# Feed-forward layers by one level of Strassen's algorithm in a two-block transformer kernel

## What was changed

A feed-forward layer now has two phases: all hidden tiles first, kept on chip, and then all down products. Both phases take their operands in 2 x 2 blocks and form seven block products where eight stood.

In phase: the first four tiles are done as before. The others are done in pairs. A job is two units of weights (two inner tiles), seven products of four matmuls each with 128 columns, written to a region of two PSUM banks. The sums of weight blocks that five of the products need are made on chip from the ring, four 128x512 operations a job, on VectorE for even jobs and on GpSimd for odd jobs. The sums of the tokens' blocks are made once a layer. The seven products are joined by a copy on ScalarE and by VectorE: for each job three 128x256 operations and one 128x128. There are 14 jobs in a layer of the first block, and 18 in each of the four others (two to a pair of tiles): 2 x 14 + 4 x 18 = 100.

Down phase: each pair of units (two hidden tiles) has seven matmuls with 512 columns into seven accumulators, PSUM banks 0 to 6. VectorE makes its four 128x512 sums of weights, GpSimd its four 128x128 sums of hidden tiles. There are 2 x 16 + 4 x 11 = 76 such pairs. The last four pairs are run product by product, and VectorE joins the seven accumulators to the four that the border reads: the first half of the tokens after products 1, 6, 5, 2 and 3, the second half after product 4, which is the last.

The loops over tiles are unrolled, and the order of the units in memory follows the new order of use.

```diff
-LEAD, TAIL = {False: 4, True: 3}, 5
+LEAD, TAIL, HELD = 4, 4, 4
...
+        self.regions = flat(self.psum[:, :, :]).rearrange("p (r s c) -> p r s c", r=4, s=8)
+        self.h_sums = flat(self.sq).rearrange("p (s k c) -> p s k c", s=4, k=4)
+        self.x_sums = flat(self.cat).rearrange("p (b s c) -> p b s c", b=HELD, s=4)
...
+    def shape(n):
+        gated = n >= 2
+        tiles, ins = FF2 if gated else FF1, 1 + gated
+        pairs = (tiles - LEAD) // 2
+        return gated, tiles, ins, pairs, pairs * ins, tiles // 2
+
...
+def in_sums(k, b, eng, fn, i, done):
+
+    s = b.sums[:, i % HELD, :, :]
+    if i >= HELD:
+        eng.wait_ge(k.job_done, fn.job0 + i - HELD + 1)
+    a11, a12, a21, a22 = unit_halves(k, eng, fn, i)
+    eng.tensor_tensor(s[:, 0, :], a21, a22, ALU.add)
+    eng.tensor_tensor(s[:, 2, :], a11, a21, ALU.subtract)
+    eng.drain()
+    eng.tensor_tensor(s[:, 1, :], s[:, 0, :], a11, ALU.subtract)
+    eng.drain()
+    eng.tensor_tensor(s[:, 3, :], a12, s[:, 1, :], ALU.subtract).then_inc(done, 1)
+
+
...
+def down_sums(k, b, eng, fn, p, done):
+
+    i = fn.jobs + p
+    s = b.sums[:, i % HELD, :, :]
+    eng.wait_ge(k.job_done, fn.job0 + i - HELD + 1)
+    b11, b12, b21, b22 = unit_halves(k, eng, fn, i)
+    eng.tensor_tensor(s[:, 0, :], b12, b11, ALU.subtract)
+    eng.tensor_tensor(s[:, 2, :], b22, b12, ALU.subtract)
+    eng.drain()
+    eng.tensor_tensor(s[:, 1, :], b22, s[:, 0, :], ALU.subtract)
+    eng.drain()
+    eng.tensor_tensor(s[:, 3, :], s[:, 1, :], b21, ALU.subtract).then_inc(done, 1)
+
+
...
+def pe_ffn(k, b, pe, w, fn, n_in, n_out, early, src, turn_out=True):
+
+    assert w.n["unit"] == fn.units, (w.n["unit"], fn.units)
+    low, high = half(0), half(1)
+
+    def lead_done(j, last):
+        if j % fn.ins == fn.ins - 1:
+            last.then_inc(k.pre_ready, 1)
+    pe_lead(k, pe, w, [k.bank(4 + f)[:, j, :] for f in range(LEAD) for j in range(fn.ins)], n_in, early, src, lead_done)
+
+    def block(out, weights, tokens):
+        for i in range(4):
+            last = pe.matmul(out, weights(i), tokens(i), start=(i == 0), stop=(i == 3), skip_group_check=True)
         return last
 
+    pe.wait_ge(k.tokens_summed, fn.n + 1)
+    hs = k.h_sums
+    for i in range(fn.jobs):
+        a, c = pe_take(k, pe, w, P), pe_take(k, pe, w, P)
+        if i == 2:
+            pe.wait_ge(k.hid_ready, fn.hid0 + LEAD)
+        if i >= HELD:
+            pe.wait_ge(k.joined, fn.joined(i - HELD))
+        out, s = k.regions[:, i % 4, :, :], b.sums[:, i % HELD, :, :].rearrange("p s (k c) -> p s k c", c=P)
+        first = pe.matmul(out[:, 0, :], a[:, 0, :], k.h[:, 0, low], start=True, stop=False, skip_group_check=True)
+        pe_hand_back(k, w, first)
+        for j in range(1, 4):
+            pe.matmul(out[:, 0, :], a[:, j, :], k.h[:, j, low], start=False, stop=(j == 3), skip_group_check=True)
+        block(out[:, 1, :], lambda j: a[:, 4 + j, :], lambda j: k.h[:, 4 + j, low])
+        pe.wait_ge(*fn.summed(k, i))
+        block(out[:, 6, :], lambda j: c[:, 4 + j, :], lambda j: hs[:, 3, j, :]).then_inc(k.freed, 2)
+        block(out[:, 2, :], lambda j: s[:, 1, j, :], lambda j: hs[:, 1, j, :])
+        block(out[:, 3, :], lambda j: s[:, 3, j, :], lambda j: k.h[:, 4 + j, high])
+        block(out[:, 4, :], lambda j: s[:, 0, j, :], lambda j: hs[:, 0, j, :])
+        block(out[:, 5, :], lambda j: s[:, 2, j, :], lambda j: hs[:, 2, j, :]).then_inc(k.job_done, 1)
+
+    units = {}
+
+    def take(p):
+        pe.wait_ge(*fn.summed(k, fn.jobs + p))
+        pe.wait_ge(k.hid_summed, fn.down0 + p + 1)
+        units[p] = pe_take(k, pe, w), pe_take(k, pe, w)
+
+    def part(name, p):
+
+        (a, c), s, x = units[p], b.sums[:, (fn.jobs + p) % HELD, :, :], k.x_sums[:, p % HELD, :, :]
+        f1, f2 = b.hid_all[:, 2 * p, :], b.hid_all[:, 2 * p + 1, :]
+        bank, lhs, rhs = {
+            1: (4, f1[:, low], a[:, 0:512]), 2: (0, f2[:, low], c[:, 0:512]), 3: (1, x[:, 3, :], c[:, 512:1024]),
+            4: (2, f2[:, high], s[:, 3, :]), 5: (6, x[:, 0, :], s[:, 0, :]), 6: (5, x[:, 1, :], s[:, 1, :]),
+            7: (3, x[:, 2, :], s[:, 2, :])}[name]
+        return pe.matmul(k.psum[:, bank, :], lhs, rhs, start=(p == 0), stop=(p == fn.downs - 1), skip_group_check=True)
+
+    pe.wait_ge(k.joined, fn.joined(fn.jobs - fn.ins - 1))
+    for p in range(2):
+        take(p)
+        for name in (1, 6, 5):
+            part(name, p)
+    pe.wait_ge(k.joined, fn.joined(fn.jobs - 1))
+    for p in range(2):
+        part(2, p)
+        part(3, p).then_inc(k.freed, 2)
+        part(7, p)
+        part(4, p).then_inc(k.job_done, 1)
+    for p in range(2, fn.downs - TAIL):
+        take(p)
+        part(1, p)
+        part(2, p)
+        part(3, p).then_inc(k.freed, 2)
+        part(6, p)
+        part(5, p)
+        part(7, p)
+        part(4, p).then_inc(k.job_done, 1)
+    last_pairs = range(fn.downs - TAIL, fn.downs)
+    for p in last_pairs:
+        take(p)
+        last = part(1, p)
+    last.then_inc(k.part_done, 1)
+    for name in (6, 5):
+        for p in last_pairs:
+            last = part(name, p)
+        last.then_inc(k.part_done, 1)
+    for p in last_pairs:
+        last = part(2, p)
+    last.then_inc(k.part_done, 1)
+    for p in last_pairs:
+        last = part(3, p)
+        if p < fn.downs - 1:
+            last.then_inc(k.freed, 2)
+    last.then_inc(k.part_done, 1)
+    for p in last_pairs:
+        last = part(7, p)
+        if p == last_pairs[0]:
+            last.then_inc(k.freed, 2)
+    last.then_inc(k.part_done, 1)
+    for p in last_pairs:
+        if p == fn.downs - 1 and turn_out:
             pe_turn_h(k, pe, n_out, 0, k.h_tok)
+        part(4, p).then_inc(k.job_done, 1)
+
+
+def act_ffn(k, b, act, fn, before_pairs=None):
+
+    for f in range(LEAD):
+        act.wait_ge(k.pre_ready, fn.lead0 + f + 1)
         if f >= 2:
+            act.wait_ge(k.hid_ready, fn.hid0 + f - 1)
+        act.activation(k.hid_act[:, f % 2, :], k.bank(4 + f)[:, 0, :], ACT.Silu if fn.gated else ACT.Relu).then_inc(
+            k.act_ready, 1)
+    if before_pairs is not None:
+        before_pairs()
+    for q in range(fn.pairs):
+        i = q * fn.ins
+        act.wait_ge(k.job_done, fn.job0 + i + fn.ins)
+        if q >= 2:
+            act.wait_ge(k.joined, fn.pair0 + q - 1)
+        act.activation(b.pre[q % 2][:, :, 7, :], k.regions[:, i % 4:i % 4 + fn.ins, 0, :], ACT.Copy).then_inc(
+            k.first_copied, 1)
+        if not fn.gated:
+            continue
+        act.wait_ge(k.joined, fn.pair0 + q + 1)
+        if q >= 1:
+            act.wait_ge(k.hid_ready, fn.hid0 + LEAD + 2 * (q - 1))
+        act.activation(k.silu[q % 2].rearrange("p (s c) -> p s c", c=P), b.pre[q % 2][:, 0, 0:4, :], ACT.Silu).then_inc(
+            k.silu_ready, 1)
+    act.wait_ge(k.part_done, 6 * fn.n + 1)
+    act.activation(k.copied, k.psum[:, 4, :], ACT.Copy).then_inc(k.part_copied, 1)
+
+
+def dve_ffn(k, b, dve, fn, n_in, before_pairs=None):
+    low, high = half(0), half(1)
+    b11, b12, b21, b22 = k.h[:, 0:4, low], k.h[:, 0:4, high], k.h[:, 4:8, low], k.h[:, 4:8, high]
+    hs = k.h_sums
+
+    dve.wait_ge(k.h_low, 2 * n_in + 2)
+    dve.drain()
+    dve.tensor_tensor(hs[:, 0, :, :], b12, b11, ALU.subtract)
+    dve.tensor_tensor(hs[:, 2, :, :], b22, b12, ALU.subtract)
+    dve.drain()
+    dve.tensor_tensor(hs[:, 1, :, :], b22, hs[:, 0, :, :], ALU.subtract)
+    dve.drain()
+    dve.tensor_tensor(hs[:, 3, :, :], hs[:, 1, :, :], b21, ALU.subtract).then_inc(k.tokens_summed, 1)
+    in_sums(k, b, dve, fn, 0, k.dve_summed)
+    for f in range(LEAD):
+        dve.wait_ge(k.act_ready, fn.lead0 + f + 1)
+        dve.tensor_tensor(b.hid_all[:, f, :], k.bank(4 + f)[:, int(fn.gated), :], k.hid_act[:, f % 2, :],
+                          ALU.mult).then_inc(k.hid_ready, 1)
+    in_sums(k, b, dve, fn, 2, k.dve_summed)
+    if before_pairs is not None:
+        before_pairs()
+
+    def join(q):
+
+        pre, i = b.pre[q % 2], q * fn.ins
+        dve.wait_ge(k.first_copied, fn.pair0 + q + 1)
+        for j in range(fn.ins):
+            got, c = k.regions[:, (i + j) % 4, :, :], pre[:, j, :, :]
+            dve.tensor_tensor(c[:, 0:5:4, :], bc(c[:, 7, :], 2), got[:, 1:3, :], ALU.add)
+        dve.drain()
+        for j in range(fn.ins):
+            got, c = k.regions[:, (i + j) % 4, :, :], pre[:, j, :, :]
+            dve.tensor_tensor(c[:, 5:7, :], bc(c[:, 4, :], 2), got[:, 4:6, :], ALU.add)
+        dve.drain()
+        for j in range(fn.ins):
+            got, c = k.regions[:, (i + j) % 4, :, :], pre[:, j, :, :]
+            dve.tensor_tensor(c[:, 1:4:2, :], c[:, 5:7, :], got[:, 3:5, :], ALU.add)
+            last = dve.tensor_tensor(c[:, 2, :], c[:, 6, :], got[:, 6, :], ALU.subtract)
+        last.then_inc(k.joined, 1)
+
+    down = 0
+    for q in range(fn.pairs):
+        pre, f = b.pre[q % 2], LEAD + 2 * q
+        out = b.hid_all[:, f:f + 2, :].rearrange("p n (h c) -> p (n h) c", c=P)
+        join(q)
```

(209 more changed lines are left out.)

## The computation

```python
y = jnp.square(jax.nn.relu(h @ mlp_w1[i])) @ mlp_w2[i]          # 1024 -> 4096 -> 1024, twice

def swiglu(h, w_gate, w_up, w_down):                             # 1024 -> 2816 -> 1024, four times
    return (jax.nn.silu(h @ w_gate) * (h @ w_up)) @ w_down
...
for l in range(DEPTH):
    h = rms_norm(x, ffn1_pre_g[l])
    x = x + FFN_RESID * rms_norm(
        swiglu(h, ffn1_w_gate[l], ffn1_w_up[l], ffn1_w_down[l]), ffn1_post_g[l])
    h = rms_norm(x, mix_pre_g[l])
    m = hybrid_mix(h, ...)
    x = x + rms_norm(m, mix_post_g[l])
    h = rms_norm(x, ffn2_pre_g[l])
    x = x + FFN_RESID * rms_norm(
        swiglu(h, ffn2_w_gate[l], ffn2_w_up[l], ffn2_w_down[l]), ffn2_post_g[l])
```

## The kernel as it stood

| | |
|---|---|
| time, median of 3 runs | 2155.99 us (2155.35 to 2159.62) |
| span of the profiled execution | 2154.4 us |
| TensorE matmul, busy | 2125.4 us (99%) |
| TensorE weight load, busy | 1554.9 us (72%) |
| VectorE, busy | 462.4 us (21%) |
| ScalarE, busy | 346.2 us (16%) |
| GpSimd, busy | 154.3 us (7%) |
| HBM read | 302.23 MB, 141 GB/s over the span |
| chain that ended last | TensorE 96%, VectorE 2%, ScalarE 1% |

### Profiler output for the unedited kernel

One profiled execution on the slowest core, in us unless ns is written; L12 is line 12 of the kernel. 1 busy time (PEld: TensorE's weight loads), 2 busy tenths in 40 slices (PEclk: granted clock), 3 DMA queues, 4 the chain that ended last, 5 costly groups with the idle time before them and its releaser, 6 DMA issues.

```text
span 2154.4 us, 25011 instructions
## 1 busy us (share of the span) xinstructions
PE 2125.4 (99%) x9640; PEld 1554.9 (72%) x9640; DVE 462.4 (21%) x1053; ACT 346.2 (16%) x794; POOL 154.3 (7%) x161
## 2 busy tenths in 40 slices
PE   8999999999999999999999999999999999999998
PEld 6876666668766666777778867777777778777776
DVE  4344000124520002100026530000200027430001
ACT  2232000012310001200024410000100025310001
POOL 0000100000120001000003500000000005300000
PEclk9999999999999999999999989999999999999999
DMA  7422544443154444544444125444744444034443
GB/s 307 132 69 91 183 151 151 149 145 118 40 194 151 153 152 140 163 150 156 150 135 155 40 79 172 152 153 137 236 154 150 153 146 138 11 118 165 154 148 117
DMA packets 82882, 304.75 MB, mean 141 GB/s; under 512 B 9264, under 2 KB 9392, under 8 KB 82416
## 3 DMA queue, kind: packets, MB, share of 16 engines
q1 hardware_dynamic: 80496, 294.93, 41.4%
q0 software_dynamic: 2304, 8.65, 1.1%
HBM read 302.23 MB, written 1.05 MB: 141 GB/s over the span
## 4 chain that ended last, share of the span: by engine, by line
PE 96%; DVE 2%; ACT 1%; DMA 0%; issue 0%; DVEq 0%; POOL 0%; ACTq 0%; SPq 0%
PE psum L249 42%; PE psum L381 24%; PE psum L648 7%; PE psum L1590 6%; PE psum L2139 4%; PE psum L322 4%; PE psum L309 3%; PE psum L333 2%; PE psum L1449 1%; PE psum L290 1%; PE psum L2514 1%; PE psum L1527 0%; DMA ring<-in_weights 0%; DVE h L1184 0%; DVE tmp L1184 0%
## 5 line engine op out<-in xcount | busy, mean ns | idle before, releaser
L249 PE MATMUL psum<-h,ring 128*128 128x256 f32 x4192 | 930.3, 380 | 7.1 <-DMA ring<-in_weights 7.1
L249 PEld LDWEIGHTS psum<-h,ring 128*128 128x128 f32 x4192 | 798.8, 191 | 165.5 <-issue 64.3
L381 PE MATMUL psum<-ring,hid 128*128 128x512 f32 x816 | 366.9, 593 | 0.0
L381 PEld LDWEIGHTS psum<-ring,hid 128*128 128x128 f32 x816 | 155.3, 190 | 151.4 <-issue 146.2
L434 ACT ACTIVATE hid_act<-psum 128x256 f32<-128x256 f32 x152 | 58.2, 383 | 1140.8 <-PE psum L249 1086.3
L451 DVE TENSOR_TENSOR hid<-psum,hid_act 128x256 f32<-128x256 f32 x102 | 43.3, 425 | 879.6 <-ACT hid_act L434 879.6
L381 PE MATMUL psum<-ring,space 128*128 128x512 f32 x400 | 175.5, 593 | 0.0
L381 PEld LDWEIGHTS psum<-ring,space 128*128 128x128 f32 x400 | 75.3, 190 | 85.2 <-issue 83.1
L309 PEld LDWEIGHTS psum<-h,ring 128*128 128x128 f32 x704 | 80.5, 192 | 4.1 <-issue 2.9
L309 PE MATMUL psum<-h,ring 128*128 128x128 f32 x704 | 81.7, 276 | 0.0
L322 PE MATMUL psum<-h,ring 128*128 128x128 f32 x704 | 80.1, 275 | 0.0
(11 more groups left out here) (353 smaller groups left out, 1400.0 us busy)
## 6 DMA issues: line engine op xcount, KB each, us to landing
ring<-in_weights SPq DMA_DIRECT2D x552, 512.0 KB, 3.4
space<-in_rows POOLq DMA_DIRECT2D x8, 512.0 KB, 8.9
space<-in_gains POOLq DMA_DIRECT2D x6, 512.0 KB, 4.5
const<-in_consts SPq DMA_DIRECT2D x1, 1493.0 KB, 11.2
h<-in_x SPq DMA_DIRECT2D x1, 1024.0 KB, 5.0
x<-in_x_tok SPq DMA_DIRECT2D x1, 1024.0 KB, 15.8
out<-x SPq DMA_DIRECT2D x2, 512.0 KB, 2.7
space<-in_params POOLq DMA_DIRECT2D x2, 509.5 KB, 8.4
```

The source lines that it names most:

```text
L249: last = pe.matmul(out, unit[:, i, :], rhs[:, i, :], start=(i == 0), stop=(i == KD - 1), skip_group_check=True)
L381: last = pe.matmul(k.psum[:, 2 * tt + b, :], hidden_tile(k, held, f, tiles, gated)[:, half(tt)], unit[:, b * 512:b * 512 + 512], start=(f ...
```

## Forecast, written ahead of the run

The prediction took TensorE, busy 99% of the span, as the bound: 2156 us, less 131 us of removed matmul work, plus about 25 us of added waits, gives 2050 us, range 2030 to 2088.

## Timing with the edit

Change in run time: -4.6%.

The changed kernel took 2059.0 us (median of 4 runs, 2054.3 to 2065.2) against 2157.2 us for the kernel before beside it. The ratio is 0.9543, 95% interval 0.9522 to 0.9563: 98 us faster. The forecast of 2050 us was 9 us low and within its range.

A forecast was written before the change was run, and what follows sets the result against it.

The forecast's parts named there:

- 66 us from 100 jobs: In phase: a job takes 6.25 us against 6.91 us for a pair of in-units, saving 0.66 us each.
- 65 us from 76 down pairs: Down phase: one of eight down matmuls, 0.858 us each, goes in each of 76 pairs.
- The feeders: Gated pair of tiles: VectorE 7.5 us with drains, 10 to 12 if slowed, GpSimd 5.2, under TensorE's 12.5 us.
- The borders: Joins before scaling: 2 us of stall in three gated layers, near nothing in the first block's two, 1 us at the end.
- The last four pairs: End of down phase: last weight sums (3 to 5 us) against three matmuls (2.6 us), costing 0.5 to 2.5 us in six layers.
- 25 us of losses: Whole kernel: time added on the path by borders, last four pairs and odd waits, about 25 us in all.
- odd waits at the phases' changes: Where phases change: unspecified waits, given no size of their own, included in the about 25 us added.
- the slowdown: VectorE's weight sums: 0.69 us each, but the same shape seen at 1.21 us, perhaps when GpSimd ran beside it.

## Afterwards

### Why the prediction was right

**The main cause: TensorE does seven block products where it did eight.** The forecast took TensorE for the bound, and it was: it was busy for 99% of the span before and 98% after. With an unused eighth product put back in every job and every down pair, and all else as changed, the kernel took 2201.6 us (one run) against 2059.0 us: 142.6 us hang on those products. That kernel is 44 us slower than the kernel before, so the whole gain comes from the products left out, and the rest of the change taken together costs. About 24 us of the 44 us come from matmuls with 128 columns where 256 stood: with eight products a job of the in phase took 7.14 us against 6.91 us for its two units before. The forecast counted 66 us from 100 jobs and 65 us from 76 down pairs. A job was forecast at 6.25 us and took 6.25 us; a down pair went from 6.87 to 6.01 us.

**The feeders keep up, though not by the forecast's terms.** The forecast gave VectorE 7.5 us for a gated pair of tiles, or 10 to 12 us if its operations should slow down beside GpSimd's, of 12.5 us. VectorE was busy for 7.5 us, and GpSimd for 6.1 us instead of 5.2 us. That the 7.5 us agree is chance: the forecast had four weight sums at 0.69 us, 2.8 us, and 0.8 us of drains, whereas the sums took 4.3 us in the pair read (two of the four slowed down, to 1.20 and 1.75 us) and drains are not counted as busy. No job waited once the phase ran. With all weight sums of the in phase on VectorE the jobs still took 6.25 us each and the kernel 2055.2 us.

**The borders.** Forecast: 2 us in each of three gated layers while the first half of the tokens is joined and scaled, and 1 us at the end, 7 us in all. Measured: 1.5 us, 1.7 us and 1.5 us there, and 0.5 us more than before at the second half of the tokens in two of them; with 0.7 us for the join at the kernel's end, 6.4 us in all. The layers of the first block added none, as forecast.

**The last four pairs.** Forecast: 0.5 to 2.5 us in each of six layers (9 us in all at the middle of that), since VectorE's last weight sums would take 3 to 5 us beside three matmuls of 2.6 us. Measured: the sums took 3.7 us with the gaps between them, and TensorE waited 1.1 us each time, 6.8 us in all.

**The step that was mis-sized: the start of the jobs.** Of its 25 us of losses the forecast left only about 9 us for odd waits at the phases' changes, and it had no term for a slower clock behind a wait. The trace has 14.5 us in one place: the start of the two layers of the first block. GpSimd there runs four 128x1024 operations on the residual (2.3 to 2.8 us each), and in each layer four of VectorE's 128x512 sums stand beside them at 2.7 to 2.8 us instead of 0.69 us. TensorE waited 4.5 us in each layer and then ran its first matmuls at a granted clock of 0.50 (1.2 GHz), which cost 2.4 us and 3.0 us more. With GpSimd's operations cut to 16 columns (most of the residual is then left out) the sums took 0.69 us, wait and slow clock were gone, and the two layers were 6.9 and 7.6 us shorter. The forecast knew the slowdown (1.21 us for such an operation in one group) but applied it only to the steady phases, where there is slack, and not to GpSimd's longer operations at the start of a layer.

**The sum.** 65 us in the jobs (6.907 - 6.253 us for each) and 65 us in the down pairs are 131 us gross. Less 14.5 (starts), 6.8 (last pairs), 6.4 (borders) and 1.0 (a fourth gated tile now goes through the lead in halves: 8 units at 16 x 0.2233 - 3.454 = 0.12 us), this leaves 102 us; the spans differ by 99.8 us (2154.4 to 2054.6). The remaining 2 us lie inside the layers and are not explained. The parts that the change does not touch cancel in that execution: the first mixer was 3.8 us shorter, at a mean granted clock of 0.97 against 0.94, the last mixer 3.4 us longer, at 0.95 against 0.98, and the part between the first two layers 0.3 us longer. The forecast had 25 us of losses; the layers show 31 us, and the medians 33 us.

### What to carry to other kernels

Here one engine was busy for 99% of the span and the two helpers below 25%. Taking work off it by arithmetic on the others paid 98 us of the 131 us that this work had cost. That needs each helper's time for a step, priced beside its neighbour and not alone, to fit under the step, as it did here. Look for the loss where a phase starts and ends, since there the buffers give no lead. List what the other engine of a shared port runs just then: in this kernel its longest instructions set the wait.

### What the runs showed of the hardware

VectorE's operations with both operands in SBUF are held up by GpSimd's for as long as the latter run: 128x512 took 0.69 us alone, 1.6 to 1.75 us beside GpSimd's 128x512 operations (1.5 us) and 2.7 to 2.8 us beside its 128x1024 operations (2.3 to 2.8 us). GpSimd's operations of 128x512 grew too, from 1.27 us to 1.5 us and more. VectorE's operations with one operand in PSUM kept their 0.42 us for 128x256 throughout. The Trainium skill, page "SBUF — State Buffer", section "SBUF: two separate sides", states that VectorE, with two SBUF inputs, and GpSimd take a shared port pair as an exclusive lock for a whole instruction, while the other blocks. The trace agrees: VectorE's held operations ended 0.5 to 0.6 us after GpSimd's, whatever time was left of it.

TensorE's granted clock was 1.00 before a wait of 4.5 us and 0.50 for 4.6 us behind it (5.3 us in the second such layer), so that this wait cost half to two thirds of its own length again. At the end of a layer of the second block three waits of 1.1, 1.5 and 1.9 us left the granted clock at 1.00 in the changed kernel. In the execution with GpSimd's residual operations cut to 16 columns the same three waits were followed by a mean granted clock of 0.60 over 3.0 us, and 16 records took 3.10 us instead of 1.95 us. So the same short waits brought the lower level in one execution and not in another, and nothing here shows what decides.
